# Both tiles of a slab by its high parts, then both by its low parts: a reordering of matmuls in a three-layer kernel

## The chip, the cores and the metric

The kernel runs on one core of one Trainium2 chip. The metric is device time in microseconds (us): the median of several runs of the same program. One more execution was taken with the hardware profiler. Its time and the span from its first to its last instruction are given beside the median.

## The reference

256 tokens of width 1024 pass through two layers of a first block and one layer of a second block, all in float32. What matters here is where the matrix products are:

```python
for l in range(2):                                  # first block
    proj = rms_norm(x) @ w_in[l]                    # 1024 x 5120: attention inputs and gates
    mixed = gate_a * (attn_a @ w_proj_a[l]) + gate_b * (attn_b @ w_proj_b[l])
    x = x + mixed @ w_out[l]                        # 1024 x 1024
    x = x + (silu(conv(h @ w_up_a)) * (h @ w_up_b)) @ w_down[l]   # h = rms_norm(x); 1024 x 5632, 2816 x 1024
proj = rmsnorm(x) @ w_in_2                          # second block: gated delta rule and linear recurrence
x = x + concat(gdn, lru) @ w_out_2                  # two halves of 512 x 1024
x = x + relu(rmsnorm(x) @ w_ff1_2)**2 @ w_ff2_2     # 1024 x 4096, 4096 x 1024
return rmsnorm(x)
```

## The kernel before, in words

**Two parts of every weight.** A float32 product is made from three matmuls on a narrower format. Each weight and each activation is split in a high part (a rounded copy) and a low part (what is left). A product is high x high, plus high weight x low activation, plus low weight x high activation.

**Slabs and tiles.** Weights come in slabs of 256 columns and up to 8 chunks of 128 rows. Three slots hold a slab's raw form (`raw`), its high part (`w_hi`) and its low part (`w_lo`). SyncE issues the DMA of slab n once the low part of slab n - 3 is made (lines 643 to 650). ScalarE makes the high part (its `split`, line 1344) once the slab n - 3 has been multiplied. VectorE makes the low part (its `split`, line 1862), or GpSimd for some slabs (line 2610). A slab feeds two tiles of 128 output rows by 256 tokens. `high_tile` (line 708) issues two matmuls a chunk for one tile, `low_tile` (line 741) one. `main_tile` (line 688) calls both, so an 8-chunk tile is 16 high matmuls and then 8 low ones. The last matmul of a tile raises `main_tile`.

**PSUM.** Main tiles go round a ring of three PSUM banks (`main_bank`, line 500). Most kinds share a bank by two; the readers of such a tile wait for both (`paired`, line 512). The kinds in `ALONE` (`x`, `xs`, `ba`, line 314) have a bank to themselves. Those are the tiles that are added to the residual stream, in the stages "out" and "down". So the first matmul of such a tile, t, waits until tile t - 3 has been read (lines 712 to 717). The reader is VectorE's `x_add` (line 1871, its instruction has line 1874).

**Stages.** A first-block layer has the stages in (20 slabs), proj, out (4 slabs), up and down in two parts of 12 and 10 hidden tiles. The second block has in (13 slabs), out lru and out gdn (4 slabs of 4 chunks each), and up and down in three parts. In a down stage a pair of tiles needs two slabs of 6 or 5 chunks: `down` (line 770) runs both tiles over the first slab and then both over the second. In out and in the last part of down, VectorE's `x_stage` (line 1876) issues for tile m: `x_add(m)`, then `x_low(m - 1)`, which makes the low part of the next stage's input (line 1868, its instruction is shown under the helper's line 1846) and waits for ScalarE's high part of it (`prep`, line 1369). Between the tiles VectorE makes low parts of weights. All of VectorE's, ScalarE's and GpSimd's work stands in one order written out by hand.

**Openings.** The first slab of a stage is run by `opening` (line 692): five chunks of both tiles by the high parts, the other three, then the low parts. TensorE's `slab_two` (line 765) runs the other slabs: `main_tile` of tile 0, then `between(2 * index)`, `main_tile` of tile 1, `between(2 * index + 1)`. `between` and `amid` are places for other matmuls: in the second block's out lru stage `between(4)` is `spread_out` (line 1183), eight matmuls whose result VectorE needs for the input of out gdn (lines 2548 to 2558). In the second block's in stage `amid` and `between` hold the delta rule.

Of the kernel before, what the change touches and what calls it, by code (L numbers as in the profile page):

```python
# [93 lines left out]
RING = 3  # L94
# [119 lines left out]
class Plan:  # L214
# [95 lines left out]
               "lconv": ["c_conv"],  # L310
               "ba": ["b_rows"], "lg": ["lg_tile"], "z": ["z_tile"], "f2": ["r_tile"]}

    WIDE = ()
    ALONE = ("x", "xs", "ba")

    def place(self):
# [82 lines left out]
def build(nc, w, consts_d, params_d, lru_d, out):  # L399
    plan = Plan(w)  # L400
    with ExitStack() as ctx:
# [22 lines left out]
        psum = ctx.enter_context(nc.psum_tensor("psum", [P, 8, 512], F32))  # L424

        def C(name, a=0, b=None):
            at, n = CONST_COLS[name]
            return cst[:, at + a:at + (n if b is None else b)]
# [17 lines left out]
        def tl(buf, i, n=T):  # L446
            return buf[:, i * n:(i + 1) * n]
# [52 lines left out]
        def main_bank(t):  # L500

            n, half = plan.at[t]
            return psum[:, n % RING, half * T:(half + 1) * T]

        def whole_bank(t):
            return psum[:, plan.at[t][0] % RING, :]

        def turned(m):

            return psum[:, BANK_SC + m % 4, 0:T]  # L510
# [5 lines left out]
        def hid_pair(i):  # L516

            return tl(hid_both, i, 2 * T)

        def hid_hi(i):  # L520
            return hid_pair(i)[:, 0:T]
# [7 lines left out]
        def hid_parts(first=0):  # L529
            return lambda i: (hid_hi(first + i), hid_lo(first + i))  # L530

        def by_chunk(buf, s):
            return part(buf, s).rearrange("p (k c) -> p k c", k=s.chunks)
# [142 lines left out]
        def _(pe):  # L676
            q = Count()

            def mul(ps, lhsT, rhs, start=True, stop=True):
                return nc.tensor.matmul(ps, lhsT, rhs, start=start, stop=stop, skip_group_check=True)  # L680

            def sides(s, t, j):

                c = slice(j * P, j * P + P)
                ps = main_bank(t)[0:s.cols, :] if s.kind == "ba" else main_bank(t)
                return ps, c, lambda a: by_parity(a)[:, j, :] if s.kind == "vd" else a[:, c]

            def main_tile(s, t, j, act, base, k0=0, first=True, last=True, middle=None, chunks=None):
                high_tile(s, t, j, act, base, k0, first, middle, chunks)
                return low_tile(s, t, j, act, k0, last, chunks)  # L690
# [17 lines left out]
            def high_tile(s, t, j, act, base, k0=0, first=True, middle=None, chunks=None):  # L708

                chunks = chunks or range(s.chunks)  # L710
                bank, half = plan.at[t]
                if first and chunks[0] == 0 and half == 0 and bank >= RING:

                    for before in plan.banks[bank - RING]:
                        for name, value in plan.readers[before]:
                            if q.due(name, value):
                                pe.wait_ge(S[name], value)
                if q.due("split_hi", s.n + 1 - RAWS):
                    pe.wait_ge(S["split_hi"], s.n + 1 - RAWS)
                hi = by_chunk(w_hi, s)  # L720
                ps, c, mine = sides(s, t, j)
                for k in chunks:

                    if q.due(act[1], base + k0 + k + 1):
                        pe.wait_ge(S[act[1]], base + k0 + k + 1)
                    if middle and k == 3 * s.chunks // 4:
                        middle()
                    starts = first and k == 0
                    if plan.kinds[t] in plan.WIDE:
                        mul(whole_bank(t), hi[:, k, c], hid_pair(act[2] + k0 + k), starts, False)  # L730
                        continue
                    ah, al = act[0](k0 + k)
                    if s.kind in ("v", "vd"):
                        mul(ps, mine(ah), hi[:, k, :], starts and half == 0, False)
                        mul(ps, mine(al), hi[:, k, :], False, False)
                    else:
                        w = hi[:, k, :] if s.kind == "ba" else hi[:, k, c]
                        mul(ps, w, ah, starts and half == 0, False)
                        mul(ps, w, al, False, False)

            def low_tile(s, t, j, act, k0=0, last=True, chunks=None):

                chunks = chunks or range(s.chunks)
                name, value = s.low
                if s.halved and j == 0:
                    value -= 1
                if q.due(name, value):
                    pe.wait_ge(S[name], value)
                lo = by_chunk(w_lo, s)
                ps, c, mine = sides(s, t, j)  # L750
                for k in chunks:
                    ends = last and k == s.chunks - 1
                    if plan.kinds[t] in plan.WIDE:
                        mm = mul(ps, lo[:, k, c], hid_hi(act[2] + k0 + k), False, ends)
                        continue
                    ah, al = act[0](k0 + k)
                    if s.kind in ("v", "vd"):
                        mm = mul(ps, mine(ah), lo[:, k, :], False, ends)
                    else:
                        mm = mul(ps, lo[:, k, :] if s.kind == "ba" else lo[:, k, c], ah, False, ends)  # L760
                if last and chunks[-1] == s.chunks - 1:
                    mm.then_inc(S["main_tile"], 1)
                return mm

            def slab_two(s, act, base, between, amid=lambda i: None):
                for j, t in enumerate(s.tiles):
                    main_tile(s, t, j, act, base, middle=lambda: amid(2 * s.index + j))
                    between(2 * s.index + j)

            def down(stage, base, n):  # L770

                for s in plan.stages[stage]:
                    last = s.index % 2 == 1
                    tiles = s.tiles if last else plan.slabs[s.n + 1].tiles
                    for j, t in enumerate(tiles):
                        mm = main_tile(s, t, j, hid, base, 0 if not last else n // 2, not last, last)
                    if not last:
                        mm.then_inc(S["first_piece"], 1)

            def stat(two=False):  # L780

                kinds = 2 if two else 1

                pe.wait_ge(S["sq_added"], q.next("sq_added", (KD - 1) * kinds))
                for n in range(kinds):
                    mul(psum[:, BANK_T + n, 0:T], C("ones"), SUMS[n]).then_inc(S["stat_sum"], 1)

            def token_factor(n, parts=False):

                if q.due("rstd", n):  # L790
                    pe.wait_ge(S["rstd"], n)
                for b in range(NB):
                    mm = mul(psum[:, BANK_T + 1, 384 + b:385 + b], RSTD[0:1, b * P:b * P + P], C("ones", 0, 1)[0:1, :])
                if parts:
                    for b in range(NB):
                        mm = mul(psum[:, BANK_T + 1, 386 + b:387 + b], by_parity(RSTD)[0:1, b, :],
                                 C("ones", 0, 1)[0:1, :])
                mm.then_inc(S["rtok_sum"], 1)

            xg = (xg_parts, "xg_lo", 0)  # L800
            hid = (hid_parts(), "hid_lo", 0)
# [22 lines left out]
            for m in range(KD):  # L824
# [4 lines left out]
                for b in range(NB):  # L829
                    mm = nc.tensor.transpose(turned(m)[:, b * P:b * P + P], xv[:, b, m * P:m * P + P], C("ident"))  # L830
# [4 lines left out]
            for l in range(DEPTH):  # L835
# [95 lines left out]
                for s in plan.stages[(l, "in")]:  # L931
# [16 lines left out]
                    def between(i):  # L948
                        if i == (0 if l else 2):
                            stat()  # L950
                        if i == (3 if l else 5):
                            token_factor(2 * l + 1, True)
# [186 lines left out]
            last = 2 * (LEVELS - 1)  # L1139
# [49 lines left out]
            for s in plan.stages[(2, "in")]:  # L1189
                def amid(i):  # L1190
                    if i == 8:
                        products_k()
                    if i == 10:
                        first_x(1)
                    if i in (12, 15, 18):
                        if i == 18:
                            turn_x(5)
                            level_ax(6)
                        else:
                            turn_x(i // 3 * 2 - 7)  # L1200
                            level_ax(i // 3 * 2 - 6)
                    if i in (13, 16):
                        level_x(i // 3 * 2 - 6)
                    if i == 13:
                        norm_sums(0, sq, ("e_kdec", 1))
                    if i == 19:
                        level_x(6)
# [105 lines left out]
            for s in pieces[:-2]:  # L1313
                for b in range(NB):
                    mm = by_token(s, b)
# [1393 lines left out]
```

## Time and profile before

| | us |
|---|---|
| median of 3 runs | 1051.65 |
| lowest, highest | 1044.12, 1056.4 |
| profiled execution, its own time | 1050.84 |
| its span | 1049.0 |
| TensorE busy in the span | 1033.0 (98%) |
| VectorE, ScalarE, GpSimd busy | 694.5, 572.5, 282.7 |

Rows of a timeline give the start, the busy time, the engine, the line, the operation with output and inputs, the shapes, and how many instructions were merged into the row. Where an engine was idle before, square brackets say how long and what ended it. PE is TensorE, DVE VectorE, ACT ScalarE, POOL GpSimd. A matmul's busy time overlaps the next one's, so a pause shorter than about 150 ns between two matmuls doesn't show as idle time; it shows in the starts.

### The profile page before, as it was taken

Reading aid. Unit: us, or ns where it says so; the run is one execution under the profiler, and the core shown is the slowest. Engines: PE = TensorE matmul, PEld = TensorE weight load, DVE = VectorE, ACT = ScalarE, POOL = GpSimd, SP = SyncE. Lnnn points to the kernel's source line nnn. Section 1 sums busy time; section 2 is a strip of 40 time slices with the busy share of each in tenths; the row PEclk is TensorE's granted clock in tenths of the full one; section 3 lists DMA queues with packets and bytes.
Section 4 is the critical chain, followed back from the end, with each engine's and each line's share of the span. In section 5 each row is a group of like instructions: output and inputs, shape, how many; then the busy total and the mean of one; then the engine's idle time right before and its main releaser. Section 6 shows DMA issues by size and latency. Waiting matters only on the chain.

```text
span 1049.0 us, 21265 instructions
## 1 busy us (share of the span) xinstructions
PE 1033.0 (98%) x9054; PEld 1007.5 (96%) x9054; DVE 694.5 (66%) x1153; ACT 572.5 (55%) x791; POOL 282.7 (27%) x179
## 2 busy tenths in 40 slices
PE   8999999999999999999999999999999999999997
PEld 7999999999999999999999999999899989999996
DVE  5762248787578665322778967866988879566563
ACT  5555466655355644554756545566658865343443
POOL 0386675100000128666740000014300034001020
PEclk9999999999999999999999999999999999999999
DMA  8644454464763665344565576447442257564741
GB/s 287 215 161 151 145 187 163 161 216 157 231 201 112 211 210 192 121 144 139 161 200 169 195 230 212 142 143 221 122 123 81 66 176 245 188 200 146 247 160 40
DMA packets 169709, 180.18 MB, mean 172 GB/s; under 512 B 4240, under 2 KB 166416, under 8 KB 169488
## 3 DMA queue, kind: packets, MB, share of 16 engines
q1 hardware_dynamic: 169616, 178.84, 52.9%
q8 instruction: 71, 1.16, 0.5%
q14 instruction: 22, 0.18, 0.1%
HBM read 177.78 MB, written 1.05 MB: 170 GB/s over the span
## 4 chain that ended last, share of the span: by engine, by line
PE 87%; DVE 7%; ACT 2%; POOL 2%; DMA 1%; issue 1%; SPq 0%; DVEq 0%; POOLq 0%; ACTq 0%
PE psum L680 86%; DVE sb_w_lo L1862 2%; POOL sb_scratch L2641 1%; DVE psum L1846 1%; DVE sb_scratch L1846 1%; ACT sb_scratch L1330 1%; DMA sb_raw<-in_w_in 1%; PE psum L907 1%; DMA sb_raw<-in_w_ff 1%; DVE sb_hid_both L1931 1%; POOL sb_scratch L2637 0%; DVE sb_scratch L2049 0%; ACT L1330 0%; DVE sb_scratch L2434 0%; ACT sb_w_hi L1330 0%
## 5 line engine op out<-in xcount | busy, mean ns | idle before, releaser
L1330 ACT ACTIVATE sb_w_hi<-sb_raw 128x2048 fp32r<-128x2048 f32 (+3 forms) x185 | 318.7, 1726 | 171.0 <-PE psum L680 110.7
L680 PE MATMUL psum<-sb_xg_hi,sb_w_hi 128*128 128x256 f32 x1656 | 399.0, 282 | 0.5 <-DVE psum L1846 0.5
L680 PE MATMUL psum<-sb_xg_lo,sb_w_hi 128*128 128x256 f32 x1656 | 393.6, 279 | 0.0
L1862 DVE TENSOR_TENSOR sb_w_lo<-sb_raw,sb_w_hi 128x2048 fp32r<-128x2048 f32 (+3 forms) x150 | 305.3, 2039 | 113.8 <-ACT sb_w_hi L1330 112.9
L680 PEld LDWEIGHTS psum<-sb_xg_hi,sb_w_hi 128*128 128x128 f32 x1656 | 311.5, 188 | 3.4 <-DVE psum L1846 0.7
L680 PEld LDWEIGHTS psum<-sb_xg_lo,sb_w_hi 128*128 128x128 f32 x1656 | 311.3, 188 | 0.4
L680 PE MATMUL psum<-sb_xg_hi,sb_w_lo 128*128 128x256 f32 x1656 | 226.8, 279 | 0.9 <-DVE sb_w_lo L1862 0.8
L680 PE MATMUL psum<-sb_hid_both,sb_w_hi 128*128 128x256 f32 x1568 | 209.6, 279 | 2.6 <-DVE sb_xt L1874 1.4
L680 PEld LDWEIGHTS psum<-sb_xg_hi,sb_w_lo 128*128 128x128 f32 x1656 | 206.8, 188 | 1.9 <-DVE sb_w_lo L1862 1.3
L680 PEld LDWEIGHTS psum<-sb_hid_both,sb_w_hi 128*128 128x128 f32 x1568 | 193.4, 188 | 5.2 <-DVE sb_xt L1874 2.4
L2610 POOL TENSOR_TENSOR sb_w_lo<-sb_raw,sb_w_hi 128x2048 fp32r<-128x2048 f32 (+1 forms) x34 | 156.0, 4593 | 106.5 <-ACT sb_w_hi L1330 97.1
L680 PE MATMUL psum<-sb_hid_both,sb_w_lo 128*128 128x256 f32 x784 | 117.0, 278 | 0.0
L680 PEld LDWEIGHTS psum<-sb_hid_both,sb_w_lo 128*128 128x128 f32 x784 | 102.5, 188 | 0.0
L2626 POOL TENSOR_TENSOR sb_rs<-sb_sq 128x256 f32<-128x256 f32 x6 | 4.8, 805 | 314.8 <-ACT sb_sq L1330 314.8
L1330 ACT ACTIVATE sb_hid_both<-sb_scratch 128x256 fp32r<-128x256 f32 x100 | 38.3, 414 | 93.3 <-DVE sb_scratch L2146 67.8
L1330 ACT ACTIVATE sb_scratch<-sb_scratch,sb_params 128x256 f32<-128x256 f32 x76 | 37.9, 554 | 31.5 <-DVE sb_scratch L2143 31.5
L2682 POOL TENSOR_TENSOR sb_scratch<-sb_scratch 128x256 f32<-128x256 f32 x32 | 21.4, 689 | 124.1 <-DVE sb_scratch L1846 124.1
L1931 DVE TENSOR_TENSOR sb_hid_both<-sb_scratch,sb_hid_both 128x256 fp32r<-128x256 f32 x100 | 51.0, 548 | 4.9 <-ACT sb_hid_both L1330 4.6
L2015 DVE CUSTOM_DVE_ANT_0 sb_scratch<-psum,sb_consts 128x512 f32<-128x512 f32 x16 | 10.4, 689 | 60.2 <-PE psum L680 60.2
L680 PE MATMUL psum<-sb_scratch 64*64 64x32 f32 (+6 forms) x728 | 48.9, 261 | 0.0
L1330 ACT ACTIVATE sb_scratch<-psum 128x256 f32<-128x256 f32 (+3 forms) x58 | 24.6, 463 | 41.0 <-PE psum L680 23.4
L680 PEld LDWEIGHTS psum<-sb_scratch 64*64 64x64 f32 (+3 forms) x728 | 41.4, 151 | 5.6 <-issue 1.7
(170 smaller groups left out, 961.7 us busy)
## 6 DMA issues: line engine op xcount, KB each, us to landing
sb_raw<-in_w_in SPq DMA_DIRECT2D x51, 1024.0 KB, 5.1
sb_raw<-in_w_up SPq DMA_DIRECT2D x44, 1024.0 KB, 5.1
sb_raw<-in_w_ff SPq DMA_DIRECT2D x21, 1024.0 KB, 5.5
sb_raw<-in_w_down SPq DMA_DIRECT2D x16, 768.0 KB, 4.4
sb_raw<-in_w_down SPq DMA_DIRECT2D x16, 640.0 KB, 4.1
sb_raw<-in_w_out SPq DMA_DIRECT2D x8, 1024.0 KB, 5.0
sb_raw<-in_w_ff SPq DMA_DIRECT2D x8, 768.0 KB, 4.4
sb_raw<-in_w_ff SPq DMA_DIRECT2D x8, 640.0 KB, 4.1
```

What stands on the lines that cost most here:

```text
L680: return nc.tensor.matmul(ps, lhsT, rhs, start=start, stop=stop, skip_group_check=True)
L907: mm = nc.tensor.transpose(psum[:, BANK_T + u % 2, i * P:i * P + P], prob_of(u)[:, i * P:i * P + P], C("ident"))
L1330: return nc.scalar.activation(out_, in_, func, **kw)
L1846: return v.scalar_tensor_tensor(out=out_, in0=a, scalar=scalar, in1=b, op0=op0, op1=op1)
L1862: v.tensor_tensor(part(w_lo, s), part(raw, s), part(w_hi, s).bitcast(F32), ALU.subtract)\
L1931: v.tensor_tensor(hid_lo(i), src, hid_hi(i).bitcast(F32), ALU.subtract).then_inc(S["hid_lo"], 1)
L2015: v.tensor_tensor_reduce(prob_of(u), psum[:, BANK_SC + u % 2, :], C(f"dil_mask{units(u)[1]}"), -HEAD ** -0.5, 3e38, ALU.add, ALU.min, dil_ ...
L2610: g.tensor_tensor(part(w_lo, s), part(raw, s), part(w_hi, s).bitcast(F32), ALU.subtract)\
L2626: g.tensor_tensor(SUMS[n], tl(sq, 2 * n) if m == 1 else SUMS[n], tl(sq, 2 * n + m % 2), ALU.add)\
L2641: g.tensor_tensor(parted(tl(qk, r)), parted(tl(qk, r)), by_parity(swap), ALU.add).then_inc(S["q_tile"], 1)
L2682: g.tensor_tensor(tl(h32, i % 4), tl(y_conv, i % 4), tl(y_conv, i % 4), ALU.mult)\
```

## The change

`slab_two` and `down` no longer finish a tile before the next one starts. They issue the high matmuls of tile 0, those of tile 1, the low ones of tile 0, those of tile 1. `slab_two` keeps the old order in the second block's in stage, so its `amid` is called there alone. `between` of both tiles comes behind the low matmuls of its tile. `opening`, the proj stage, the first slab of out lru, the `ba` slab and the last down stage (`by_token`) don't use these functions or are left alone. The lines on `WIDE` go; it was empty, so they did nothing.

```diff
             def slab_two(s, act, base, between, amid=lambda i: None):
+                if s.stage == (2, "in"):
+                    for j, t in enumerate(s.tiles):
+                        main_tile(s, t, j, act, base, middle=lambda: amid(2 * s.index + j))
+                        between(2 * s.index + j)
+                    return
                 for j, t in enumerate(s.tiles):
-                    main_tile(s, t, j, act, base, middle=lambda: amid(2 * s.index + j))
+                    high_tile(s, t, j, act, base)
+                for j, t in enumerate(s.tiles):
+                    low_tile(s, t, j, act)
                     between(2 * s.index + j)
 
             def down(stage, base, n):
@@ -772,8 +769,11 @@
                 for s in plan.stages[stage]:
                     last = s.index % 2 == 1
                     tiles = s.tiles if last else plan.slabs[s.n + 1].tiles
+                    k0 = n // 2 if last else 0
                     for j, t in enumerate(tiles):
-                        mm = main_tile(s, t, j, hid, base, 0 if not last else n // 2, not last, last)
+                        high_tile(s, t, j, hid, base, k0, not last)
+                    for j, t in enumerate(tiles):
+                        mm = low_tile(s, t, j, hid, k0, last)
                     if not last:
                         mm.then_inc(S["first_piece"], 1)
```

## Rows read from the trace of the kernel before

**Rows 1.** The page: busy time, share of the span, instructions.
```profile
PE 1033.0 (98%) x9054; PEld 1007.5 (96%) x9054; DVE 694.5 (66%) x1153; ACT 572.5 (55%) x791; POOL 282.7 (27%) x179
```

**Rows 2.** Waits of TensorE: for whom, us in total, times, longest.
```profile
PE psum L680 <- DVE sb_xt L1874: 1.4, 1, 1.4
...
PE psum L680 <- DVE sb_w_lo L1862: 0.8, 1, 0.8
```

**Rows 3.** Windows, TensorE: stretch, length, busy (matmuls), granted clock, DMA share, GB/s.
```profile
187.00:372.00 185.00, 185.00 (x1573) 1.00 0.59 188
388.00:414.00 26.00, 26.00 (x223) 1.00 0.51 166
...
541.00:718.00 177.00, 177.00 (x1563) 1.00 0.59 191
866.00:998.00 132.00, 132.00 (x1123) 1.00 0.65 207
```

**Rows 4.** Timeline of TensorE in layer 0's out stage.
```profile
169.84 1.98 PE L680 MATMUL psum<-sb_hid_both,sb_w_hi 128*128 128x256 f32 x16
171.65 1.07 PE L680 MATMUL psum<-sb_hid_both,sb_w_lo 128*128 128x256 f32 x8
172.75 0.72 PE L680 MATMUL psum<-sb_hid_both,sb_w_hi 128*128 128x256 f32 x4
```

**Rows 5.** Timeline of VectorE and GpSimd in the same stage.
```profile
166.05 3.56 DVE L1846 SCALAR_TENSOR_TENSOR sb_xg_lo<-sb_xt,sb_params,sb_xg_hi 128x256 fp32r<-128x256 f32 x1 [0.55 <-ACT sb_xg_hi L1330]
169.54 2.83 DVE L1862 TENSOR_TENSOR sb_w_lo<-sb_raw,sb_w_hi 128x2048 fp32r<-128x2048 f32 x1
172.29 0.41 DVE L1874 TENSOR_TENSOR sb_xt<-sb_xt,psum 128x256 f32<-128x256 f32 x1
...
164.03 5.31 POOL L2610 TENSOR_TENSOR sb_w_lo<-sb_raw,sb_w_hi 128x2048 fp32r<-128x2048 f32 x1 [2.35 <-ACT sb_w_hi L1330]
```

**Rows 6.** Timeline of VectorE and TensorE in layer 0's second down stage.
```profile
344.67 1.49 DVE L1862 TENSOR_TENSOR sb_w_lo<-sb_raw,sb_w_hi 128x1280 fp32r<-128x1280 f32 x1 [1.00 <-ACT sb_w_hi L1330]
346.07 0.41 DVE L1874 TENSOR_TENSOR sb_xt<-sb_xt,psum 128x256 f32<-128x256 f32 x1
...
346.63 1.34 PE L680 MATMUL psum<-sb_hid_both,sb_w_hi 128*128 128x256 f32 x10
...
348.40 1.34 PE L680 MATMUL psum<-sb_hid_both,sb_w_hi 128*128 128x256 f32 x10
```

**Rows 7.** Timeline of TensorE, VectorE, ScalarE, GpSimd where the second block begins.
```profile
718.28 0.28 PE L680 MATMUL psum<-sb_xg_hi,sb_w_hi 128*8 128x256 f32 x1
...
716.65 1.42 DVE L1846 SCALAR_TENSOR_TENSOR sb_xg_lo<-sb_xt,sb_gfg,sb_xg_hi 128x256 fp32r<-128x256 f32 x2
...
716.77 0.51 ACT L1330 ACTIVATE sb_xg_hi<-sb_xt,sb_gfg 128x256 fp32r<-128x256 f32 x1 [0.49 <-DVE sb_xt L1874]
...
717.67 3.75 POOL L2626 TENSOR_TENSOR sb_rs<-sb_rs,sb_sq 128x256 f32<-128x256 f32 x2 [0.27 <-ACT sb_sq L1330]
```

**Rows 8.** Timeline of TensorE, VectorE, ScalarE in the second block's out stages.
```profile
840.84 1.99 PE L680 MATMUL psum<-sb_rs,sb_consts 8*128 8x256 f32 x8
...
858.43 1.19 PE L680 MATMUL psum<-sb_hid_both,sb_w_hi 128*128 128x256 f32 x8 [1.41 <-DVE sb_xt L1874]
...
840.83 1.06 DVE L1874 TENSOR_TENSOR sb_xt<-sb_xt,psum 128x256 f32<-128x256 f32 x3
842.87 1.42 DVE L2553 TENSOR_TENSOR sb_scratch<-sb_scratch,psum 128x256 f32<-128x256 f32 x4 [0.98 <-PE psum L680]
...
846.16 0.41 DVE L1874 TENSOR_TENSOR sb_xt<-sb_xt,psum 128x256 f32<-128x256 f32 x1
846.50 1.21 DVE L1862 TENSOR_TENSOR sb_w_lo<-sb_raw,sb_w_hi 128x1024 fp32r<-128x1024 f32 x1
...
857.96 0.41 DVE L1874 TENSOR_TENSOR sb_xt<-sb_xt,psum 128x256 f32<-128x256 f32 x1
...
854.74 1.92 ACT L1330 ACTIVATE sb_w_hi<-sb_raw 128x2048 fp32r<-128x2048 f32 x1 [2.35 <-DMA sb_raw<-in_w_ff]
```

More of the change, by code:

```diff
@@ L311 @@
                "ba": ["b_rows"], "lg": ["lg_tile"], "z": ["z_tile"], "f2": ["r_tile"]}
-    WIDE = ()
     ALONE = ("x", "xs", "ba")
@@ L503, in main_bank @@
             return psum[:, n % RING, half * T:(half + 1) * T]
-        def whole_bank(t):
-            return psum[:, plan.at[t][0] % RING, :]
         def turned(m):
@@ L728, in high_tile @@
                     starts = first and k == 0
-                    if plan.kinds[t] in plan.WIDE:
-                        mul(whole_bank(t), hi[:, k, c], hid_pair(act[2] + k0 + k), starts, False)
-                        continue
                     ah, al = act[0](k0 + k)
@@ L752, in low_tile @@
                     ends = last and k == s.chunks - 1
-                    if plan.kinds[t] in plan.WIDE:
-                        mm = mul(ps, lo[:, k, c], hid_hi(act[2] + k0 + k), False, ends)
-                        continue
                     ah, al = act[0](k0 + k)
```

## The prediction, made before the changed kernel was run

> **What bounds the kernel now.** I read the page's busy line first. TensorE is busy for 98% of the span and VectorE, the next, for 66% [rows 1]. So the matmuls in a row set the time, and a change counts only as far as TensorE stands still longer or shorter, or issues at another pace. The list of what TensorE waits for comes next. In the stages that change it holds one wait that can be seen, 1.4 us for `x_add`. The one wait for a low part, 0.8 us [rows 2], falls in the second block's in stage, where the order stays. So there is hardly a wait that later low matmuls could remove.
>
> Then I asked for windows inside the long up and down stages, where TensorE is never idle. Between 187 and 372 us 1573 matmuls took 185 us, 117.6 ns each. Between 541 and 718 us, where the second layer does the same work, 1563 took 177 us, 113.2 ns each. Between 866 and 998 us it is 117.5 ns again [rows 3]. The granted clock is 1.00 in all of them, its upper level of 2.4 GHz. So there are two paces 4.4 ns apart, and each lasts over a stage boundary and over hundreds of microseconds. Ahead of each of the three long stretches TensorE does the fp32 matmul of a norm, a short break in the flow, and behind it the pace is once the one and once the other for like work. The change doesn't touch those places, but it moves what comes before them. The 12 us between the lowest and highest run are of the size that such a difference makes.
>
> **What the change removes and adds.** No matmul is added or taken away: 8 chunks are 32 high and 16 low matmuls a slab in either order. The only edits with a cost are those of time. With an 8-chunk slab and 113 ns a matmul (16 in 171.65 - 169.84 = 1.81 us [rows 4]) three things move:
> - The low part is wanted 16 matmuls later, 1.8 us. By the waits that is worth 0: VectorE's and GpSimd's splits are in time today.
> - Tile 0 ends 8 low matmuls before the slab's end instead of a whole tile, 24 matmuls. Kinds that share a bank are read after tile 1 in either order, and tile 1 ends where it did. So in, up and the fa, fb and f2 kinds don't change: 0.
> - Tile 1 starts 8 matmuls (0.9 us) sooner. In the out and down stages, where each tile has its own bank, it needs the bank of tile t - 3 that much sooner. That tile, the first of the slab before, also ended later. The room between its end and the start that wants its bank falls from 48 matmuls to 24 with 8 chunks, from 24 to 12 with 4 chunks, and in down stages from 36 or 30 to 18 or 15. `x_add` must fit in it, and VectorE's hand-written order puts splits and `x_low` around it.
>
> I went through the places one by one, with each engine's queue in its order.
>
> *Out stages of layers 0 and 1.* VectorE does `x_low(0)` (3.56 us, drawn out beside GpSimd's split of 5.31 us), a split of 2.83 us and only then `x_add(2)`, from 172.29 to 172.70 [rows 5]. Tile 2 has ended well before in either order, so this time stands. Today the tile that wants its bank should start at 171.65 + 8 x 0.113 = 172.56 and starts at 172.75 [rows 4]: 0.2 us lost. In the new order it should start at 171.65 and still starts at 172.75: 1.1 us lost, 0.9 more. The next tiles then find their banks read. At the stage's end `x_add(6)` moves from about 2.7 to 0.9 us before the end, but five chunks of both tiles of the opening (20 matmuls, 2.3 us) cover `x_low(5)` to `x_low(7)`; if they didn't, each missing `x_low` would cost its 0.6 us. Layer 1 shows the same rows 354 us later. Together +1.8 us. Below this: 0, if GpSimd's split no longer drags `x_low(0)`. Above: 2 x 1.6, if the last `x_low` is late too.
>
> *Down stages.* The six have 24 pairs of tiles. In the tightest sort (5 chunks, layer 0) VectorE's split runs from 344.67 to 346.16 and `x_add` of the pair's first tile follows; the next pair starts at 346.63 and its second tile at 348.40 [rows 6]. In the new order the pair's first tile ends at about 346.3, `x_add` runs to 346.7, and the second tile wants the bank at 346.63 + 10 x 0.118 = 347.81. There are 1.1 us to spare: 0. With 6 chunks there is more. If a split got in between, its 1.49 us would cost up to 0.6 us a pair (a rival below).
>
> *Layer 1's last down stage into the second block.* The `ba` slab is short: 10 high and 5 low matmuls, then the last three chunks. The last of these wants `xg_lo(7)` at 718.28, and VectorE's two last `x_low` end at 718.07 [rows 7]. This has almost no room. The `ba` slab starts 19 matmuls before that, at 716.1. Today tile 6 ended 15 matmuls before 716.1; in the new order it ends 5 before, and `x_add(6)` can start at about 715.75, only 0.6 ahead of `x_add(7)`. Behind it ScalarE still has a high part of 0.51 us and two squares of 0.4 and 0.5 us for tile 6, so the high part of tile 7 starts at 717.5 instead of 716.77 [rows 7]. `x_low(7)` ends at about 718.7: +0.45 us. GpSimd's adds of the squares, 3.75 us for two beside VectorE's split [rows 7], end later too, and the norm's matmuls behind the next tile wait for them. I take another 0.35: +0.8 us. Ends: 0.4 and 1.6.
>
> *The second block's out stages* (4 chunks, 12 matmuls or 1.36 us a tile). `spread_out` starts today at 840.84, behind tile 4 [rows 8]. In the new order tile 5's high matmuls come first. They want the bank of tile 2, whose `x_add` is the first or second of the three at 840.83, so they start at 841.25 and end at 842.2. Tile 4's low ones end at 842.65, and `spread_out` ends at about 844.5 instead of 842.8. VectorE waits for it (0.98 us idle at 842.87 [rows 8]) and everything behind it in its queue moves by 1.65: four multiplies, four `hid_low`, `x_add(5)` (846.16 becomes 847.8), the split of out gdn's slab 1 (846.50 becomes 848.15) [rows 8]. That split frees the raw slot of the first up slab. Its DMA lands later by as much, so ScalarE, which waits for it until 854.74 today [rows 8], waits until 856.4, and the high part of tile 2 behind this, `x_low(2)` and `x_add(4)` move from 857.96 to about 859.6. The last tile's high matmuls start at 860.05 instead of 858.43 [rows 8]. But behind them stand only 16 matmuls for both tiles (1.8 us), not 12 for one (1.36): the stage ends at 861.9 instead of 859.9. +2.05 us. The bank waits on the way (tiles 5, 8, 9, 13: 0.8, 0.5, 0.5, 0.9) lie before this and are covered by it. Ends: 0.5, if the DMA lands when it does today because less runs beside it; 3.5, if the longer bank waits add up.
>
> The sum is 0.9 + 0.9 + 0.8 + 2.05 = 4.65 us. The profiled execution took 1050.84 us (its span 1049.0 and 1.84 around it), which is 0.8 below the median, so I keep its own time as base: 1050.84 + 4.65 = 1055.5 us. From the ends 0 + 0.4 + 0.5 and 3.2 + 1.6 + 3.5 this alone gives 1051.7 to 1059.1.
>
> The pace is the larger unknown. If all stretches ran at the faster one, (1573 + 223 + 1123) x 4.4 ns = 12.8 us would go; if all ran at the slower one, 1563 x 4.4 ns = 6.9 us would come [rows 3]. Nothing in the new order picks one, so I take the mix as it stands, 0, and keep both ends.
>
> One rule would remove this unknown. The Trainium skill, page "TensorE: Matmul & The Clock Gate", section "Back-to-back issue gap", gives a lone gap of N / 2.4 + 2.5 ns at the full clock, 109.2 ns for 256 columns. By it a matmul costs the same in either order and there is one pace, so only the stall sum is left and the range would be 1052 to 1059. The trace doesn't agree: 113.2 and 117.6 ns at the same granted clock [rows 3]. I keep both paces.
>
> **Rivals.**
> - *The pace falls to the faster side* in the long stretches, since new bank waits and later norms draw it anew: 1055.5 - 12.8 = 1042.7. For it: the pace did change at pauses. Against: three stretches would have to agree.
> - *The pace falls to the slower side* everywhere: 1055.5 + 6.9 = 1062.4. Same reasons.
> - *The stalls are absorbed:* bank waits only shift idle time that the stages' ends have anyway, and the 0.2 us of today goes too: 1050.5. For it: VectorE has idle time in every one of these stages. Against: at 172.70 the bank is late by VectorE's queue, which the order of matmuls doesn't touch.
> - *The low part's later need is what counts:* it takes away waits. All waits for low parts are 0.8 us [rows 2], so at best 1050.0. Against: none lies in a stage that changes.
> - *The other side, slower by over 1%:* the down stages turn bound by the bank. If VectorE's split ends after tile 0's new end plus the room, that is over 1.1 us later than the 346.16 of today [rows 6], `x_add` is late for each pair. The split could start as late as `x_add` would, and then 12 pairs of 5 chunks lose 0.6 us and 12 of 6 chunks 0.1: 8.4 us, 1063.9. Against: the split waits for ScalarE, which is released at the end of the first slab in either order.
>
> **How the numbers follow.** Forecast (stalls of some 4.65 us, pace mixed as now) 0.55; faster pace 0.16; slower pace 0.09; absorbed 0.09; low parts 0.04; down stages bound 0.07. A measurement of this kernel can tell about 1% from no change, 10.5 us: below 1041.1 or above 1062.2. Faster by over 1% needs the faster pace everywhere and less than 3.1 us of stalls: 0.08. Slower by over 1%: about all of the down rival, most of the slower pace's: 0.15. The rest, 0.77, is no change. The range reaches from near the faster pace's time to just above the slower pace's: 1044 to 1063. The forecast's own range is 1051.7 to 1059.1.
>
> **What would show it.** In the changed kernel's timeline: at the start of tile 5 of both first-block out stages a pause of about 1.1 us ended by `x_add`; no such pause in down stages; `spread_out` ending near 844.5 (from the same stage start) and the last out tile starting 3.2 us after the new landing of the first up slab; and no longer list of waits for `w_lo`. The windows of the long stretches, matmuls per us, show the pace. The forecast is wrong if the pace differs in all long stretches, or if the waits for `sb_xt` in down stages are more than one.

## The result, and the profile after

| | before | after |
|---|---|---|
| median, us | 1048.2 (20 runs) | 1058.68 (20 runs) |
| lowest, us | 1041.97 | 1050.8 |
| ratio after / before | | 1.0097, 95% interval 1.0071 to 1.0123 |
| profiled execution, its span | 1050.84, 1049.0 | 1055.45, 1053.6 |

The kernel became 1.0% slower by the ratio; the interval lies clear of no difference, but the change stays within the bound of 1% that the prediction set for "no change". The medians are 10.5 us apart. The ratios leave out one disturbed execution of before, 1705.45 us, and every run over 1.5% above the fastest of its kernel, in one call below 14 of the 29 runs of before, so medians over all runs are given beside them and the argument goes by these. The profiled execution of after is 4.6 us longer than that of before, and the median 10.5. These two numbers are what the experiments had to explain.

The page of the changed kernel, its busy line and one group of TensorE (busy, mean ns, idle before and its releaser):

```profile
PE 1035.9 (98%) x9054; PEld 1010.1 (96%) x9054; DVE 697.6 (66%) x1153; ACT 572.6 (54%) x791; POOL 282.6 (27%) x179
...
L676 PE MATMUL psum<-sb_hid_both,sb_w_hi 128*128 128x256 f32 x1568 | 201.4, 280 | 4.5 <-DVE sb_xt L1874 3.4
```

Its waits of TensorE (for whom, us, times, longest):

```profile
PE psum L676 <- DVE sb_xt L1874: 3.4, 6, 0.9
...
PE psum L676 <- DVE sb_w_lo L1862: 1.0, 2, 0.8
```

The same count of matmuls, TensorE still busy for 98% [rows 1]. The waits for `x_add` grew from 1.4 us once to 3.4 us in six pieces; those for a low part did not shrink, 1.0 instead of 0.8 [rows 2]. So the stalls moved as the sum had them. The windows hold the other part. I took three inside the long up and down stages, of the same length in both kernels. The kernel before:

```profile
190.00:370.00 180.00, 180.00 (x1531) 1.00 0.59 188
545.00:700.00 155.00, 155.00 (x1370) 1.00 0.58 189
880.00:985.00 105.00, 105.00 (x894) 1.00 0.59 187
```

The changed kernel, in the same stretches:

```profile
190.00:370.00 180.00, 180.00 (x1531) 1.00 0.59 188
545.00:700.00 155.00, 155.00 (x1318) 1.00 0.56 182
880.00:985.00 105.00, 105.00 (x929) 1.00 0.65 205
```

Layer 0 ran at the slow pace in both (180 us / 1531 = 117.6 ns a matmul). Layer 1 went from fast (113.1) to slow (117.6), the second block from slow (117.4) to fast (113.0). TensorE is never idle there and the clock is 1.00 throughout. Over a layer's 1,584 up and down matmuls one way costs 6.6 us (layer 1's up and down stages last 180.2 us before and 186.8 after), and the other gives back 5.2 (155.1 and 149.9 us in the second block, up to its last down stage). In this pair of profiles they nearly cancel, and what is left is mostly the stalls. The median saw more.

**The out stages.** TensorE in layer 1's out stage of the changed kernel, around tile 5:

```profile
524.57 1.98 PE L676 MATMUL psum<-sb_hid_both,sb_w_hi 128*128 128x256 f32 x16
527.47 0.74 PE L676 MATMUL psum<-sb_hid_both,sb_w_hi 128*128 128x256 f32 x4 [0.93 <-DVE sb_xt L1874]
```

Tile 4's 16 high matmuls take 1.81 us, so tile 5 should start at 526.38 and starts at 527.47: 1.1 us late, where before lost 0.2 [rows 4]. In layer 0 of this trace the matmuls ahead ran at the slow pace, so the tile was wanted later, at 171.17, and its start at 171.81 is only 0.6 us late. Now the second block, TensorE first (the pause at tile 5, `spread_out`, the last tile), then VectorE (its read of `spread_out`, the late `x_add(4)`) and ScalarE (the first up slab):

```profile
847.94 1.07 PE L676 MATMUL psum<-sb_hid_both,sb_w_hi 128*128 128x256 f32 x8
849.46 1.20 PE L676 MATMUL psum<-sb_hid_both,sb_w_hi 128*128 128x256 f32 x8 [0.44 <-DVE sb_xt L1874]
...
851.03 1.99 PE L676 MATMUL psum<-sb_rs,sb_consts 8*128 8x256 f32 x8
...
867.82 1.18 PE L676 MATMUL psum<-sb_hid_both,sb_w_hi 128*128 128x256 f32 x8 [0.78 <-DVE sb_xt L1874]
...
853.06 1.41 DVE L2553 TENSOR_TENSOR sb_scratch<-sb_scratch,psum 128x256 f32<-128x256 f32 x4 [1.50 <-PE psum L676]
...
867.36 0.41 DVE L1874 TENSOR_TENSOR sb_xt<-sb_xt,psum 128x256 f32<-128x256 f32 x1
...
864.12 1.92 ACT L1330 ACTIVATE sb_w_hi<-sb_raw 128x2048 fp32r<-128x2048 f32 x1 [1.72 <-DMA sb_raw<-in_w_ff]
```

The stage starts at 832.89 us before and 841.07 after, so after's rows are 8.18 later to begin with. VectorE's read of `spread_out` moved from 842.87 to 853.06, 2.0 us beyond that; the landing that ScalarE waits for from 854.74 to 864.12, 1.2; `x_add(4)` from 857.96 to 867.36, 1.2; the last tile from 858.43 to 867.82, 1.2 [rows 8]. The chain has the links of the prediction, but the DMA lands only 1.2 us later where I had 1.65.

**A down stage**, the pair of [rows 6] in the new order, TensorE and VectorE:

```profile
345.45 1.34 PE L676 MATMUL psum<-sb_hid_both,sb_w_lo 128*128 128x256 f32 x10
346.62 2.52 PE L676 MATMUL psum<-sb_hid_both,sb_w_hi 128*128 128x256 f32 x20
...
346.24 0.42 DVE L1874 TENSOR_TENSOR sb_xt<-sb_xt,psum 128x256 f32<-128x256 f32 x1
346.82 0.42 DVE L1874 TENSOR_TENSOR sb_xt<-sb_xt,psum 128x256 f32<-128x256 f32 x1 [0.17 <-PE psum L676]
```

Both tiles' 20 high matmuls run in one piece. The second one's ten start at about 347.8, and the bank they want was read by 346.66: 1.1 us to spare, as worked out. Layer 0's two down stages last 33.92 and 28.27 us in both kernels.

**Where the second block begins**, TensorE, VectorE:

```profile
725.58 0.28 PE L676 MATMUL psum<-sb_xg_lo,sb_w_hi 128*8 128x256 f32 x1
726.27 0.29 PE L676 MATMUL psum<-sb_xg_hi,sb_w_hi 128*8 128x256 f32 x1 [0.41 <-DVE sb_xg_lo L1846]
...
729.01 1.19 PE L676 MATMUL psum<-sb_xg_hi,sb_w_lo 128*128 128x256 f32 x8 [0.16 <-DVE sb_w_lo L1862]
...
725.20 1.02 DVE L1846 SCALAR_TENSOR_TENSOR sb_xg_lo<-sb_xt,sb_gfg,sb_xg_hi 128x256 fp32r<-128x256 f32 x1 [0.56 <-ACT sb_xg_hi L1330]
726.14 2.82 DVE L1862 TENSOR_TENSOR sb_w_lo<-sb_raw,sb_w_hi 128x2048 fp32r<-128x2048 f32 x1
```

`x_low(7)` comes 0.6 us late for the `ba` slab. Behind it in VectorE's queue stands the split of the first full slab, which ends at 728.96 and holds TensorE again, for 0.3 us (729.01 instead of 728.70).

### The profile page after: what moved, and what is told of

It is laid out like the page before. It is cut to its first block, busy times and chain, and to the rows that moved or that the text cites. A ratio compares the mean times of both kernels' runs of the same rounds, so it can differ in the third digit from the quotient of the medians.

```text
span 1053.6 us, 21265 instructions
## 1 busy us (share of the span) xinstructions
PE 1035.9 (98%) x9054; PEld 1010.1 (96%) x9054; DVE 697.6 (66%) x1153; ACT 572.6 (54%) x791; POOL 282.6 (27%) x179
## 4 chain that ended last, share of the span: by engine, by line
PE 80%; DVE 9%; POOL 4%; ACT 3%; issue 2%; DMA 1%; SPq 0%; POOLq 0%; DVEq 0%; ACTq 0%
PE psum L676 79%; DVE sb_w_lo L1862 2%; POOL sb_w_lo L2610 1%; POOL sb_scratch L2641 1%; DVE sb_scratch L1846 1%; ACT sb_scratch L1330 1%; DVE psum L1846 1%; ACT sb_w_hi L1330 1%; DVE sb_xg_lo L1846 1%; POOL sb_scratch L2650 1%; DMA sb_raw<-in_w_ff 1%; DMA sb_raw<-in_w_in 1%; PE psum L907 1%; DVE sb_hid_both L1931 0%; ACT L1330 0%
## 5 line engine op out<-in xcount | busy, mean ns | idle before, releaser
L676 PE MATMUL psum<-sb_xg_hi,sb_w_lo 128*128 128x256 f32 x1656 | 213.9, 280 | 1.0 <-DVE sb_w_lo L1862 1.0
L676 PE MATMUL psum<-sb_hid_both,sb_w_hi 128*128 128x256 f32 x1568 | 201.4, 280 | 4.5 <-DVE sb_xt L1874 3.4
L676 PEld LDWEIGHTS psum<-sb_xg_hi,sb_w_lo 128*128 128x128 f32 x1656 | 201.4, 188 | 2.0 <-DVE sb_w_lo L1862 1.4
L676 PEld LDWEIGHTS psum<-sb_hid_both,sb_w_hi 128*128 128x128 f32 x1568 | 189.6, 189 | 7.5 <-DVE sb_xt L1874 4.9
L676 PE MATMUL psum<-sb_hid_both,sb_w_lo 128*128 128x256 f32 x784 | 107.4, 279 | 0.0
L676 PEld LDWEIGHTS psum<-sb_hid_both,sb_w_lo 128*128 128x128 f32 x784 | 98.2, 189 | 0.3 <-issue 0.3
```

## Experiments: one part of the change at a time

My theory at this point: stalls of some 4 us, most of them in the out stages, and on top a draw of the paces. Its rivals: a cost in the down or up stages that the profile doesn't show, or paces that depend on the order. Each kernel of this group has the new order in one kind of stage only, the old one elsewhere:

```diff
-                if s.stage == (2, "in"):
+                if not (s.stage[1] == "down"):
```

(the same in `down`; `("up", "in")` and `"out"` in the other two).

> The new order in the six down stages alone; every other stage keeps the old order. Stall theory (bank waits in the out stages and one late low part where the second block begins): only the 0.8 us at the second block's start, since there VectorE adds tile 6 later; no bank wait in down stages. Time about 1 us over the kernel before. Down rival (banks late for each pair): up to 8 us more, with waits for x_add in the down stages. Pace theory (the new order itself makes the long stretches slow): a part of the 10.5 us that the result shows goes with the down stages' share of the matmuls, some 3 us.

> The new order in the up stages and the first block's in stages alone. There the tiles share a bank and every reader waits for both, so the stall theory expects no change: within 1 us of the kernel before, apart from the draw of the pace. If the new order itself makes matmuls slower or picks the slower pace, this kernel, with most of the reordered matmuls, shows most of the gap: 5 us or more.

> The new order in the out stages alone (first block's two, out lru from its second slab, out gdn). Stall theory: 0.9 + 0.9 + 1.7 to 2.1 us, so about +3.7 us over the kernel before and all of the extra bank waits. If the rest of the 10.5 us follows from a pace that is drawn again after these stalls, the median is 5 to 10 us over with the long stretches at 117.6 ns a matmul; if the pace goes with the order inside the up stages, the gap stays near 4 us.

| new order in | median, us | lowest, highest | ratio to before, interval |
|---|---|---|---|
| down only | 1049.56 | 1037.88, 1056.87 | 1.0004, 0.9959 to 1.0048 |
| up and in only | 1049.95 | 1042.59, 1057.04 | 1.0042, 0.9997 to 1.0086 |
| out only | 1056.29 | 1045.82, 1061.66 | 1.0079, 1.0029 to 1.0128 |

The kernel before, in the same call, had a median of 1050.97 (29 runs, 1036.14 to 1056.68). By the medians the cost is in out, +5.3 us; down only and up and in only lie 1.4 and 1.0 us below the kernel before. But each kernel spreads over 14 us or more, and stalls of 1 or 2 us can't be sized in that. The spread itself had to be removed.

## Experiments: the paces held

In the out, up and down stages of these traces the pace changes only within a few matmuls behind a pause of TensorE or a norm's fp32 matmul. So I gave TensorE six short pauses (the recorded expectations say five; the edit makes six), behind such fp32 matmuls: eight matmuls behind in the three first up stages, some 50 behind in layer 1's in stage. At each TensorE waits until its own tile just issued is done.

```diff
             def slab_two(s, act, base, between, amid=lambda i: None):
+                if (s.stage[1], s.index, *s.stage[2:]) in (("up", 1, 0), ("in", 3)) and s.stage != (2, "in") or \
+                        (s.stage, s.index) == ((2, "up", LAST), 3):
+                    pe.wait_ge(S["main_tile"], s.tiles[0])
```

> The changed kernel with five short pauses of TensorE: behind the norm's fp32 matmuls (second slab of each first up stage, fourth slab of the first block's in stages, fourth slab of the last up stage) it waits until its own matmuls so far have ended. Each costs 0.2 to 0.3 us. Theory: the slower pace is what the flow falls into behind fp32 matmuls, and a plain pause puts it back to 113 ns a matmul. Then all long stretches run at 113.2 ns and the time is near 1050.84 - 12.8 + 4.3 + 1.3 = 1043.6 us, under the kernel before. If the pace is drawn at random at any pause, or belongs to the new order, the time stays at 1055 to 1060 us.

It took 1041.01 us, 1040.27 to 1041.91 over six runs; 17.7 us less than the changed kernel, and its spread fell from 10 us to 1.6. A pause in its timeline, TensorE at the second up slab of layer 0:

```profile
185.42 0.59 PE L676 MATMUL psum<-sb_rs,sb_consts 128*128 128x256 f32 x2
185.66 1.29 PE L676 MATMUL psum<-sb_xg_hi,sb_w_lo 128*128 128x256 f32 x8
187.01 0.39 PE L676 MATMUL psum<-sb_xg_hi,sb_w_hi 128*128 128x256 f32 x1
```

Behind the fp32 matmuls (`sb_rs,sb_consts`) stand 8 low ones. The last of them starts at 186.68, the next matmul should start 0.118 us later, at 186.80, and starts at 187.01: 0.2 us given. And its long stretches, all at the fast pace:

```profile
190.00:370.00 180.00, 180.00 (x1588) 1.00 0.60 195
545.00:700.00 155.00, 155.00 (x1370) 1.00 0.57 184
880.00:985.00 105.00, 105.00 (x928) 1.00 0.64 201
```

Then the same pauses went into the kernel before, and into kernels with one part of the change, so that the stalls could be measured with the pace out of the way.

> The kernel before with the same five pauses. With the pace settled at 113 ns in all long stretches what is left between this kernel and the settled changed one (1041.0 us) is the stalls of the new order. Stall theory: 4.3 us less, 1036.7 us. If part of the 10 us of the result was a cost of the order itself at either pace, the difference is larger, 8 to 10 us: 1031 to 1033. The spread over runs falls to under 2 us as in the settled changed kernel.

> The new order in the out stages alone, with the five pauses. Stall theory: 0.9 + 0.9 + 1.7 = 3.5 us over the settled kernel before, about 1040.2 us. If the out stages' stalls are partly given back later, less than 2.

> The new order in the down stages alone, with the five pauses. Stall theory: only the late low part and the late sums of squares where the second block begins, +0.8 us over the settled kernel before, 1037.5 us. If the delay is taken back in the second block's mixer or its out stages, 0. Bank waits in down stages would make it 8.

| with the six pauses | median, us | above the first | ratio to before, interval |
|---|---|---|---|
| kernel before | 1036.95 | | 0.9927, 0.9898 to 0.9956 |
| new order in down only | 1038.29 | 1.3 | 0.9931, 0.9901 to 0.9961 |
| new order in out only | 1039.84 | 2.9 | 0.9941, 0.9913 to 0.9969 |
| changed kernel | 1041.01 | 4.1 | 0.9898, 0.9853 to 0.9942 |

(The last row ran in the call of the group before, on the same chip.) The columns of medians are what to read: they compare runs with the pace held. The stalls of the whole change are 1041.01 - 1036.95 = 4.1 us, against 4.65 predicted. Out has 2.9 (predicted 3.85), down with its passage into the second block 1.3 (0.8). They add up to 4.2, so up and in cost nothing that these medians show; the traces agree, for layer 0's up and down stages last 66.10, 32.64, 54.40 and 27.20 us with the pauses, in the kernel before and in the changed one alike. The kernel before with pauses has the lowest median of all that ran, 12.3 us below its own time without them in the same call (1049.2). Its long stretches are fast as well:

```profile
190.00:370.00 180.00, 180.00 (x1587) 1.00 0.60 194
545.00:700.00 155.00, 155.00 (x1370) 1.00 0.57 184
880.00:985.00 105.00, 105.00 (x929) 1.00 0.65 205
```

**Two causes of stalls, taken away one by one.** First `spread_out`: out lru's slab 2 goes back to the old order, so that it stands again right behind tile 4. Tile 5 then starts behind it as well, so this takes away its wait for a bank too.

```diff
-                if not (s.stage != (2, "in")):
+                if not (s.stage != (2, "in") and (s.stage, s.index) != ((2, "out", "lru"), 2)):
```

> The settled changed kernel, but out lru's third slab keeps the old order, so spread_out stands right behind tile 4 again. Theory of the prediction (spread_out 1.7 us late moves VectorE's queue and the DMA of the first up slab): 1.0 to 1.7 us less than the settled changed kernel, 1039.6 us. If the bank waits of out gdn alone make the loss, no change, 1041.0.

1040.02 us (1039.28 to 1046.38, 12 runs), 1.0 less than with the whole change. TensorE in its out stage: the low matmuls of tile 4, `spread_out`, then tile 5 without a wait for its bank.

```profile
834.05 0.62 PE L676 MATMUL psum<-sb_hid_both,sb_w_lo 128*128 128x256 f32 x4
834.59 1.99 PE L676 MATMUL psum<-sb_rs,sb_consts 8*128 8x256 f32 x8
836.51 1.19 PE L676 MATMUL psum<-sb_hid_both,sb_w_hi 128*128 128x256 f32 x8
```

In this profile the second block's out stages last 27.16 us. In the seven profiles with the new order throughout them they last 28.39 to 29.07, in the six with the old order 25.50 to 27.25. So one execution shows 1.2 to 1.9 us gone where the medians show 1.0.

Second, VectorE's queue in the first block's out stages: the split between `x_low(0)` and `x_add(2)` moves behind `x_add(2)`, with the new order everywhere and the pauses.

```diff
             (x_stage, VectorE)
+                late = []
+                        if late:
+                            split(late.pop())
+                    elif len(slabs) == 4 and s.index == 0 and not x_first:
+                        late.append(s.n + SLOTS)
```

> The settled changed kernel, with one move in VectorE's order in the first block's two out stages: the split behind x_low(0) is made after x_add(2) instead of before it. Theory: the 1.1 us pause at tile 5 in both stages comes from this queue, x_low(0) drawn out by GpSimd and then the split. Then x_add(2) is done at its tile's end, both pauses go, and the time is 1.8 to 2.2 us under the settled changed kernel (1041.0), 1039.0. If x_add(2) is late for x_low(0) alone, half or less of that.

The median is 1038.99 us, 2.0 less, as expected, but on another chip than the 1041.01 and with a wider spread: four runs at 1036.8 to 1038.0, one at 1040.0, three at 1043.5 to 1047.0. The trace is the firmer evidence. Layer 0's out stage in it, VectorE, then TensorE:

```profile
167.88 0.41 DVE L1881 TENSOR_TENSOR sb_xt<-sb_xt,psum 128x256 f32<-128x256 f32 x1
168.21 2.49 DVE L1869 TENSOR_TENSOR sb_w_lo<-sb_raw,sb_w_hi 128x2048 fp32r<-128x2048 f32 x1
...
168.17 3.79 PE L676 MATMUL psum<-sb_hid_both,sb_w_hi 128*128 128x256 f32 x32
```

`x_add(2)` ends at 168.3, and 32 high matmuls of both tiles run in one piece from 168.17. The wait of 1.1 us is gone, and so is the 0.2 us that the kernel before lost at this place. From proj to the end of out a layer lasts 33.45 us here, 34.66 in the changed kernel with pauses and 33.77 in the kernel before with pauses.

## Experiments: what picks the pace

4.1 us of stalls leave 10.5 - 4.1 = 6.4 us of the medians' difference. Twenty runs aren't few, but they came once, so the changed kernel was run again. Beside it: six pauses ahead of the fp32 matmuls instead of behind them. My theory was that only what comes behind the fp32 matmul counts.

> The changed kernel with the five pauses at the same places, but ahead of the fp32 matmuls instead of behind them. Theory: the fp32 matmul brings the flow into either pace and only a pause behind it settles it. Then this kernel is spread as the changed one, 1050 to 1061 us with a median near 1058 plus 1 for the pauses. If any pause of the flow near there settles it, the time is 1041 us with a spread under 2.

> The changed kernel once more, beside the kernel before on the same chip. Stalls account for 4.1 us. If the new order also makes the slow pace likelier, the ratio is near 1.01 again, most runs at 1057.5 to 1061 us, while the kernel before has a good part of its runs at 1042 to 1050. If the rest of the first result was the draw of the pace alone, the ratio is near 1.004 and the shares of slow stretches are alike.

The theory fell. With the pauses ahead the median was 1041.43 (1040.14 to 1046.61), as good as behind but for one run of six. That run is the profiled one, and its third stretch is slow, the other two fast:

```profile
190.00:370.00 180.00, 180.00 (x1587) 1.00 0.61 195
545.00:700.00 155.00, 155.00 (x1370) 1.00 0.58 184
880.00:985.00 105.00, 105.00 (x894) 1.00 0.62 192
```

The changed kernel came out as before: 1059.57 us (1049.39 to 1061.58, 7 runs, ratio 1.0084, interval 1.0047 to 1.012). Its profiled execution took 1059.39 and is slow in all three stretches:

```profile
190.00:370.00 180.00, 180.00 (x1530) 1.00 0.59 188
545.00:700.00 155.00, 155.00 (x1319) 1.00 0.57 180
880.00:985.00 105.00, 105.00 (x894) 1.00 0.62 192
```

So the times can be read by stretches. All slow costs 6.65 + 6.65 + 5.2 = 18.5 us over all fast: 1041.0 + 18.5 = 1059.5 for the changed kernel, 1036.95 + 18.5 = 1055.5 for the one before. Within 2 us of that or above lie 19 of the changed kernel's 27 runs, and 34 of the 115 of before. (In the two calls that ran both kernels it is 14 of 20 against 3 of 20, and 5 of 7 against 2 of 14.) The new order makes the slow pace likelier. The last run asks which part does it: the changed kernel with the old order back in the out stages alone, no pauses.

```diff
-                if s.stage == (2, "in"):
+                if s.stage == (2, "in") or s.stage[1] == "out":
```

> The changed kernel with the old order back in the out stages only; no pauses added. Of the stalls about 1.3 us are left (the down stages alone, with the pace settled, cost that). Of 98 runs of the kernel before 29 took over 1054.5 us, its time with all long stretches at the slow pace; of 27 runs of the changed kernel 19 took over 1057.6 us, its own such time, and with the out stages alone changed 6 of 12 did. If the out stages' stalls, which lie right ahead of the norms' fp32 matmuls, are what draws the slow pace, this kernel draws as the kernel before does: its median lies near 1050, and about 3 of 10 runs near 1037 + 1.3 + 18.5 = 1056.8. If the slow pace comes with the new order wherever it stands, most runs lie near 1056.8 and the median is 1055 or more.

The median was 1043.62 us (1036.81 to 1056.91, 12 runs), beside 1048.47 of the kernel before; ratio 0.9991, interval 0.9954 to 1.0028. One run of 12 lay near 1056.8, in the same call 2 of 17 of the kernel before lay near its slow end. Against the changed kernel's 1059 that is 15 us less, where the stalls taken away are 2.8. So, as far as 12 runs show, the extra slow pace needs the new order in the out stages, and in the up, in and down stages that order doesn't bring it. Whether the out stages alone suffice is less clear: six of the 12 runs of out only lay above 1058, but in that call 14 of 29 runs of the kernel before were within 2 us of their slow end too.

**How the pace gets to a long stretch.** The kept traces show more than a draw. These are the 11 us ahead of and behind layer 1's norm in its first up stage (its fp32 matmuls start at 540.67 before and 541.20 after), the kernel before first:

```profile
529.00:540.00 11.00, 11.00 (x96) 1.00 0.53 176
542.00:553.00 11.00, 11.00 (x99) 1.00 0.59 192
```

The changed kernel:

```profile
529.00:540.00 11.00, 11.00 (x100) 1.00 0.55 180
542.00:553.00 11.00, 11.00 (x96) 1.00 0.60 192
```

Slow ahead and fast behind in the one, fast ahead and slow behind in the other. The 14 traces have 42 norms of this form (two fp32 matmuls between low ones) with at least 39 matmuls in a row on either side, and behind every one of the 42 the pace is the other one. So what counts is the pace that reaches the norm. In layers 0 and 1 it was fast in 13 of 14 cases where the out stage had the new order and VectorE the old one, and in 6 of 12 where the out stage had the old order. The new order's pause at tile 5, 0.6 to 1.1 us, was followed by the fast pace 13 times of 14; the 0.2 us that the old order loses there 6 times of 9, and three times the stream ran slow through that place without a pause. Layer 1 of the kernel before is one of the other three: fast up to tile 5, slow behind its short pause, fast behind the norm. The changed kernel's longer pause keeps the stream fast up to the norm, and so it is slow behind it, through the whole up and down stages.

The pauses of the experiments fit. Behind the norm (first up stages, layer 1's in stage) the pace was fast behind all 24 of them in six traces. Right ahead of the norm's fp32 matmuls nothing was turned round: fast stayed fast in layers 0 and 1, slow stayed slow in the second block. This account is read from traces and no run was made to test it. It has a loose end: with VectorE's split moved (the run at 1038.99) there is no pause at tile 5, and the fast pace reached both norms all the same.

## Why the prediction was right or wrong

The time lies 3.2 us above the forecast, inside the range and inside the forecast's own. The change is within 1% as forecast. But the likeliest case had a median 3.85 us above that of before, and it was 10.5; one term of the sum failed. That the time came out so near is in part luck: the base of 1050.84 us was one execution with two of three long stretches slow, 2.6 us above the median of before, and this made up for some of what the pace term lacked.

- **Bound by TensorE, low parts and waits for them worth 0:** held. 98% busy, waits for low parts 1.0 us.
- **Out stages of layers 0 and 1, +0.9 each:** held. A pause ended by `x_add` at tile 5, 1.1 us where the matmuls ahead ran at the fast pace, 0.6 in layer 0 of the first profile, where they ran slow. Moving the split from ahead of `x_add(2)` to behind it took some 2 us away in the two layers together.
- **Down stages 0, with 1.1 us to spare:** held; no bank wait in them, in layer 0 their length is the same in either order, and the rival that had them bound by it is out.
- **Second block's start, +0.8:** the size held (its in stage is 0.8 us longer in the profiled pair; it lasts 117.2 to 117.6 us in the nine traces with the new order in down, 116.6 to 116.8 in the five with the old), but only one of its two causes. `x_low(7)` is late as worked out. The other part that the trace shows is VectorE's split that is queued behind `x_low(7)`, and no wait for GpSimd's sums is seen there; I had followed ScalarE's and GpSimd's queues there and stopped at VectorE's last `x_low`.
- **Second block's out stages, +2.05:** the chain held, 1.66 measured (28.67 us for 27.01, from the stages' first matmul at 841.07 and 832.89 to the first of the up stage at 869.74 and 859.90). Late by its own measure is the DMA, 1.2 us instead of 1.65: VectorE's read moved by 2.0 us, and the landing by less. Over all traces the stages last 28.4 to 29.1 us with the new order and 25.5 to 27.3 with the old, so 2.05 lies well inside. By the medians 1.0 of it goes with `spread_out` and tile 5's bank wait. The rest stays where only other tiles have the new order, so not all bank waits are covered by the late landing, as I had said. My "3.2 us" from the landing to the last tile was a slip; my own times are 3.65 apart, and it was 3.7.
- **Stalls in all, 4.65:** 4.1 measured with the paces held.
- **The rivals on the pace:** the slower side everywhere, given 0.09 and 1062.4 us, is the nearest to what most runs did: 19 of 27 lie at or near its end, with 1059.4 us in the one that was profiled slow throughout. The profiled execution that the windows above show has one stretch changed each way.
- **"Nothing in the new order picks one, so I take the mix as it stands, 0":** this step failed. The mix moved to the slow side by about 6.4 us in the median. The new order in the out stages, which stand ahead of the norm's fp32 matmuls, makes the slow pace likelier. I had both ends of this term (12.8 down, 6.9 up) from the windows, and I had written that the change moves what comes before the places where the pace is drawn; I then gave the middle, as if a mix of one execution were its mean. The trace of the kernel before held a sign of the side: the pace turns at each norm, and layer 1 came to its norm slow, and so left it fast, only behind the short pause at tile 5, which I knew the change would lengthen. The Trainium skill, page "TensorE: Matmul & The Clock Gate", section "Back-to-back issue gap", states one gap for an isolated matmul, 109.2 ns for 256 columns at the full clock; by it this term would have been left out altogether. The traces of all these kernels don't agree: they show two paces, 113.2 and 117.5 ns, at a granted clock of 1.00.

What stays open: what the two paces are, why a norm's fp32 matmuls turn one into the other, and why a pause of 1.1 us is followed by the fast pace more often than one of 0.2. The counts at tile 5 point to the pause, but the run without it reached its norms fast as well, so the spacing of high and low matmuls isn't ruled out; no run tells these apart.

## What to carry to other kernels

When tiles are interleaved to let one operand come later, what pays is the bank of the tile three before: work out the room between its end and its next use, then walk the reader's queue, for a split ahead of the reader costs as much as a slow reader. When times of one kernel fall into groups, count matmuls per us inside its long stretches and just ahead of them before comparing orders; a short wait of TensorE for its own tile near each norm held the pace here, took 12 us off the kernel before, and made differences of 1 us measurable. Interleaving itself earned nothing, since there was no late low part to hide.

## What the runs showed of the hardware

- TensorE has two paces for the same matmuls at the same granted clock, 113.2 and 117.5 ns for 256 columns, each held for 100 us and more, over stage boundaries.
- Behind a norm's two fp32 matmuls, standing between low ones, the pace was the other one in 42 of 42 places with long runs on either side. With a self-wait right ahead of them it stayed what it was, in 3 of 3.
- Six self-waits of about 0.2 us bring most runs to the fast pace, 1.2% (kernel before) to 1.7% (changed kernel) of the time by the medians. They do so ahead of the fp32 matmul as well as behind it, but not always: 9 of the 62 runs with pauses behind lie 4 us or more above their kernel's median, as do 1 of the 6 with pauses ahead.
- The share of runs within 2 us of the time with all stretches slow, or above it, was 19 of 27 with the change, 34 of 115 without it, and 1 of 12 with all of it but the out stages.
